# Down-projection of a Strassen-like FFN: weight sums on GpSimd instead of VectorE, a later operand load, and a plainer order of the closing steps

## The diff under test

The weight sums of the down-projection (`down_sums`, 32 operations of 128 x 768 or 128 x 640) move from VectorE's loop to GpSimd, in a loop of their own behind the pairs. On SyncE's queue, operand load 0 and the load of the residual quadrant C11 change places and move: both now come after the stores of pair 20. ScalarE makes the first two high parts of operand 0 ahead of the copy p5 of the last pair and not after it, and both engines make the parts of operand 1 within units 0 to 2 and not ahead of unit 0. The closing steps on VectorE are put in another order; in particular each diagonal now follows the accumulation that it preceded, and the last one follows six scalings of the second kind.

```diff
@@ SyncE
-            last = 7 * (UP_PAIRS - 1)
             for pair in range(UP_PAIRS - 1):
...
                 elif pair == UP_PAIRS - 2:
                     sp.wait_ge(tw_low, 5 * pair + 5)
                     row_load_down(0, 1, 0)
-                    sp.wait_ge(q_done, last + 1)
-                    down_operand_load(0)
                 gated_store(pair)
+            last = 7 * (UP_PAIRS - 1)
+            for p in range(4):
+                sp.wait_ge(h_out[p], H_OUT + 64)
             sp.wait_ge(tw_low, 5 * UP_PAIRS)
+            residual_load(C11)
+            sp.wait_ge(q_done, last + 1)
+            down_operand_load(0)
             sp.wait_ge(q_done, last + 3)
             for half in range(2):
                 row_load_down(0, 0, half)
             down_operand_load(1)
-            for p in range(4):
-                sp.wait_ge(h_out[p], H_OUT + 64)
-            residual_load(C11)
             sp.wait_ge(q_done, last + 5)
             residual_load(C21)
@@ ScalarE
                 elif more:
                     weights_high(n, "B")
+                else:
+                    for part_of in range(2):
+                        down_operand_high(0, part_of)
 
                 act.wait_ge(q_done, 7 * pair + 4)
                 if pair:
                     act.wait_ge(c22_done, pair)
                 part(p5, pair, "Z")
                 if pair == 0:
                     weights_high(1, "A")
-                elif not more:
-                    for part_of in range(2):
-                        down_operand_high(0, part_of)
...
             down_weights_high(2)
-            for part_of in range(3):
-                down_operand_high(1, part_of)
             for u in range(LAST_STEP):
                 if u + 3 < 2 * UNITS:
                     down_weights_high(u + 3)
-                if u >= 4 and u % 4 < 3:
+                if u % 4 < 3:
                     down_operand_high(u // 4 + 1, u % 4)
@@ VectorE
-            def down_sums(g, name, p):
...
-            for part_of in range(3):
-                down_operand_low(1, part_of)
             for u in range(LAST_STEP):
-                g, n = divmod(u, UNITS)
-                if n < 4:
-                    down_sums(g, "T3", n)
-                    down_sums(g, "T2", n)
-                if 8 <= n < 12:
-                    down_sums(g, "T4", n - 8)
-                if 13 <= n < 17:
-                    down_sums(g, "T1", n - 13)
                 if u + 3 < 2 * UNITS:
                     down_weights_low(u + 3)
-                if u >= 4 and u % 4 < 3:
+                if u % 4 < 3:
                     down_operand_low(u // 4 + 1, u % 4)
                 accumulate(u)
             down_weights_low(2 * UNITS - 1)
-            accumulate_part(0, 0)
-            nc.vector.memset(ps[:, 0, FIN_COLUMN:FIN_COLUMN + 11], 0.0).then_inc(fin_zero, 1)
-            accumulate_part(0, 1)
+            for p in range(3):
+                accumulate_part(0, p)
+                if p == 0:
+                    nc.vector.memset(ps[:, 0, FIN_COLUMN:FIN_COLUMN + 11], 0.0).then_inc(fin_zero, 1)
             final_diagonal(0)
-            accumulate_part(0, 2)
-            final_scale(0, 0)
             accumulate_part(0, 3)
-            final_scale(0, 1)
-            final_scale(0, 2)
-            accumulate_part(1, 0)
-            final_scale(0, 3)
-            final_scale(0, 4)
-            accumulate_part(1, 1)
-            final_scale(0, 5)
-            final_diagonal(1)
-            final_scale(0, 6)
-            accumulate_part(1, 2)
-            final_scale(0, 7)
-            final_scale(1, 0)
-            final_scale(1, 1)
-            accumulate_part(1, 3)
-            for t in range(2, 5):
+            for p in range(4):
+                for t in range(2 * p, 2 * p + 2):
+                    final_scale(0, t)
+                accumulate_part(1, p)
+                if p == 2:
+                    final_diagonal(1)
+            for t in range(KT):
                 final_scale(1, t)
-            final_diagonal(2)
-            for t in range(5, KT):
-                final_scale(1, t)
+                if t == 5:
+                    final_diagonal(2)
             for t in range(KT):
                 final_scale(2, t)
@@ GpSimd, behind the loop over the pairs
+            def down_sums(g, name, p):
+
+                b11, b12, b21, b22 = [d_rows[r][p // 2][:, p % 2, 0:DOWN_GROUPS[g] * P] for r in range(4)]
+                if name == "T3":
+                    for r in (1, 3):
+                        pool.wait_ge(row_in[r][p // 2], 16 * (OCTETS + g + 1))
+                    nc.gpsimd.tensor_tensor(b12, b22, b12, ALU.subtract).then_inc(dw_sum, 1)
+                elif name == "T2":
+                    pool.wait_ge(dw_low, UNITS * g + p + 1)
+                    pool.wait_ge(dw_sum, dw_sum_at(g, "T3", p))
+                    nc.gpsimd.tensor_tensor(b11, b12, b11, ALU.add).then_inc(dw_sum, 1)
+                elif name == "T4":
+                    pool.wait_ge(row_in[2][p // 2], 16 * (OCTETS + g + 1))
+                    pool.wait_ge(dw_low, UNITS * g + 8 + p + 1)
+                    pool.wait_ge(dw_sum, dw_sum_at(g, "T2", p))
+                    nc.gpsimd.tensor_tensor(b12, b21, b11, ALU.subtract).then_inc(dw_sum, 1)
+                else:
+                    pool.wait_ge(dw_low, UNITS * g + 4 + p + 1)
+                    pool.wait_ge(dw_sum, dw_sum_at(g, "T4", p))
+                    nc.gpsimd.tensor_tensor(b11, b22, b11, ALU.subtract).then_inc(dw_sum, 1)
+
+            for g in range(2):
+                for p in range(4):
+                    down_sums(g, "T3", p)
+                    down_sums(g, "T2", p)
+                for name in ("T4", "T1"):
+                    for p in range(4):
+                        down_sums(g, name, p)
```

## The program it belongs to

```python
def layer_forward(...):
    ...
    h = x + merged @ w_out
    g, u = jnp.split(rms_norm(h, norm_ffn_w) @ w_gate_up, 2, axis=-1)
    h = h + (jax.nn.silu(g) * u) @ w_down
    return h, new_state
...
y_prompt = rms_norm(hp, norm_final_w)
y_sample = rms_norm(hs, norm_final_w)
```

## Where the time went without the edit

| | value |
|---|---|
| median of 3 runs | 2036.56 us (2036.14 to 2037.2) |
| the profiled execution | 2036.56 us, span in the profile 2034.8 us |
| granted TensorE clock, mean | 0.987 of full speed |
| PE (TensorE matmul) busy | 1965.3 us, 97% |
| DVE (VectorE) busy | 1365.1 us, 67% |
| ACT (ScalarE) busy | 832.0 us, 41% |
| POOL (GpSimd) busy | 553.4 us, 27% |
| share of PE in the chain that ended last | 82% |
| PE idle time in the waits, 1640 us to the end | 1.2 us, once, for the diagonals of L2972 |

### One profiled run, no edit

How to read it: one execution, slowest core, us unless ns; L and a number is a source line. 1 busy time by engine, 2 the same in 40 slices (tenths; PEclk the granted TensorE clock), 3 DMA queues, 4 the chain that set the end, 5 groups by cost and what they waited for, 6 DMA issues and landing times.

```text
span 2034.8 us, 35900 instructions
## 1 busy us (share of the span) xinstructions
PE 1965.3 (97%) x14476; PEld 1898.1 (93%) x14476; DVE 1365.1 (67%) x2052; ACT 832.0 (41%) x1426; POOL 553.4 (27%) x438
## 2 busy tenths in 40 slices
PE   8989999999999989899999979999999999999998
PEld 8978888889989989899999979989999999999998
DVE  6567776765566546966668796765665656586676
ACT  5334545442222235455554424643333333343343
POOL 0110000001345434224142223044454444310012
PEclk9999999999999989999999989999999999999999
DMA  8311010142355465755755543123232222383322
GB/s 317 102 36 33 25 33 25 33 184 86 105 175 177 158 231 198 281 186 199 228 192 198 206 142 136 55 81 111 87 111 81 98 106 91 129 341 136 133 95 89
DMA packets 112725, 276.29 MB, mean 136 GB/s; under 512 B 13233, under 2 KB 29553, under 8 KB 106033
## 3 DMA queue, kind: packets, MB, share of 16 engines
q1 hardware_dynamic: 112560, 273.99, 38.5%
HBM read 188.79 MB, written 85.16 MB: 135 GB/s over the span
## 4 chain that ended last, share of the span: by engine, by line
PE 82%; DVE 11%; issue 2%; ACT 2%; DMA 1%; POOL 1%; SPq 0%; DVEq 0%; ACTq 0%; POOLq 0%
PE ps L1209 25%; PE ps L1210 24%; PE ps L1211 24%; PE ps L1402 1%; DVE tmp L2299 1%; DVE negmax L2521 1%; DVE t_lo L2292 1%; PE ps L1304 1%; DVE s_lo L2292 1%; PE ps L1310 1%; PE ps L1518 1%; DVE pt_lo L2292 1%; PE ps L1461 1%; PE ps L1465 1%; DMA xn_lo<-xn_spill 1%
## 5 line engine op out<-in xcount | busy, mean ns | idle before, releaser
L1209 PE MATMUL ps<-s_hi,t_hi 128*128 128x272 f32 x1344 | 393.1, 292 | 19.5 <-DVE s_lo L2292 18.5
L1210 PE MATMUL ps<-s_hi,t_lo 128*128 128x272 f32 x1344 | 391.0, 291 | 0.0
L1211 PE MATMUL ps<-s_lo,t_hi 128*128 128x272 f32 x1344 | 389.6, 290 | 0.0
L1209 PE MATMUL ps<-sx_hi,t_hi 128*128 128x272 f32 x1232 | 356.8, 290 | 0.5 <-issue 0.5
L1210 PE MATMUL ps<-sx_hi,t_lo 128*128 128x272 f32 x1232 | 356.7, 290 | 0.0
L1209 PEld LDWEIGHTS ps<-s_hi,t_hi 128*128 128x128 f32 x1344 | 257.0, 191 | 22.3 <-DVE s_lo L2292 14.5
L1210 PEld LDWEIGHTS ps<-s_hi,t_lo 128*128 128x128 f32 x1344 | 256.8, 191 | 0.0
L1211 PEld LDWEIGHTS ps<-s_lo,t_hi 128*128 128x128 f32 x1344 | 256.7, 191 | 0.0
L1211 PE MATMUL ps<-sx_lo,t_hi 128*128 128x272 f32 x880 | 255.3, 290 | 0.0
L1209 PEld LDWEIGHTS ps<-sx_hi,t_hi 128*128 128x128 f32 x1232 | 234.6, 190 | 0.7 <-issue 0.6
L1210 PEld LDWEIGHTS ps<-sx_hi,t_lo 128*128 128x128 f32 x1232 | 234.3, 190 | 0.0
(11 more groups left out here) (281 smaller groups left out, 4811.6 us busy)
## 6 DMA issues: line engine op xcount, KB each, us to landing
t_row<-in_weights SPq DMA_DIRECT2D x48, 512.0 KB, 5.5
s_raw<-s_x SPq DMA_DIRECT2D x21, 1088.0 KB, 5.6
w_stage<-in_weights SPq DMA_DIRECT2D x35, 512.0 KB, 3.8
s_y<-hg SPq DMA_DIRECT2D x44, 272.0 KB, 2.1
d_raw<-s_y SPq DMA_DIRECT2D x7, 1632.0 KB, 7.9
raw<-in_weights SPq DMA_DIRECT2D x22, 512.0 KB, 4.4
hg<-in_weights SPq DMA_DIRECT2D x22, 512.0 KB, 4.4
d_raw<-s_y SPq DMA_DIRECT2D x7, 1360.0 KB, 5.9
```

The source lines that it names most:

```text
L1209: nc.tensor.matmul(out, wh, xh, start=start, stop=False, skip_group_check=onto)
L1210: nc.tensor.matmul(out, wl, xh, start=False, stop=False, skip_group_check=onto)
L1211: return nc.tensor.matmul(out, wh, xl, start=False, stop=stop, skip_group_check=onto)
```

## Timing with the edit

The kernel now needs 0.77% more time.

The changed kernel took 2052.32 us (median of 4, 2051.01 to 2054.84) against 2036.85 us (median of 4) before: ratio 1.0077, 95% interval 1.0062 to 1.0092, so 15.5 us slower. The execution that was profiled is the fastest of it, 2048.32 us, with a span of 2046.5 us, 11.7 more than before. The work up to the last pair is the same; by the first copy of that pair (p1, at 1769.84 us before and 1767.73 after) this execution was 2.1 us ahead, so what the change did is 13.8 us here.

A forecast was written before the change was run, and what follows sets the result against it. TensorE was taken as the limit where the change acts. The time before plus turn, tail and GpSimd terms, 2036.6 + 3.4 + 4.4 + 0.5, gave 2044.9 us, range 2040.8 to 2049.5; slower was given 0.87.

The forecast's parts named there:

- GpSimd at 0.5 us: Down-projection sums on GpSimd: T3 and T2 of one unit take 4.6 us against TensorE's 4.5; 0.5 us for a late unit.
- VectorE's 28 us buy nothing: Down-projection: 32 weight sums, about 28 us, leaving VectorE for GpSimd gain nothing, as TensorE is the limit.
- VectorE keeps ahead: Down-projection: condition for the sums' move gaining nothing; no wait showed VectorE holding TensorE, whose only idle time was 1.2 us.
- The turn into the down-projection, 3.4 us: Last pair: operand load 0 lands near 1782.5, p5 ends near 1785.3, TensorE's sixth product stalls about 3.4 us.
- The closing steps, 4.4 us: Tail: first two diagonals behind their accumulations, +1.9 us each; six scalings ahead of the last, +0.6; 4.4 us longer.

## Looking back

### Why the prediction missed

The forecast was 2044.9 us with a range up to 2049.5, slower as it turned out; the kernel took 2052.3. It was the sum of three terms: 3.4 us at the turn into the down-projection, 4.4 us in the closing steps, 0.5 us for the sums on GpSimd.

**The main cause.** Two parts make most of the 15.5 us: the move of the 32 weight sums to GpSimd and the new closing order. Which is larger depends on what it is laid on. The sums cost 3.1 us alone, 7.6 us on top of the new load order (2040.2 to 2047.8), and with them alone put back the changed kernel took 2047.2 us, 5.1 us less; the closing order cost 6.4 us alone (2043.3) and 4.5 us as the last part (2047.8 to 2052.3). Each of these times has an interval of 2 to 3 us to either side, so which of the two parts is larger is not settled. What puts the time outside the forecast is the sums, for the closing order had been given 4.4 us and they 0.5.

While GpSimd runs a sum of two SBUF operands, VectorE's subtraction of two SBUF operands waits for its end, and the other way round: 1.97 us instead of 0.95 for weights, 2.92 instead of 1.28 for a part of operand 1; with the sums on VectorE the short times came back. So the two sums of a unit on GpSimd (T3 and T2) and VectorE's two subtractions form one chain of 5.4 us per unit, where TensorE needs 4.5, and TensorE waited 2.9 us at unit 4, the first that needs operand 1. The Trainium skill, page "SBUF — State Buffer", section "Who interferes with whom", has the rule: a VectorE instruction with two SBUF inputs contends with a GpSimd instruction that reads SBUF, and the later one blocks fully. The trace agrees, by the ends of the instructions and by the accumulation with one operand in PSUM, which stayed at 0.71 us under the sums.

**The step that failed: GpSimd at 0.5 us.** The prediction set the sum's own time (4.6 us for two, scaled from another GpSimd operation) against TensorE's 4.5 and gave 0.5 us for a late unit. It asked whether GpSimd would keep up, and not what GpSimd would do to VectorE's remaining work. The term measured 3.1 us alone, 5.1 us by taking it out, and 7.6 us on top of the new load order. The kernel before showed the sign already, at the end of the last pair, in its own timeline:

```profile
1784.30 2.29 POOL L3215 TENSOR_TENSOR u<-u,res_inv 128x544 f32<-128x544 f32 x1
...
1785.30 2.11 DVE L2292 TENSOR_TENSOR dw_lo<-d_row,dw_hi 128x768 fp32r<-128x768 f32 x1
...
1787.96 0.94 DVE L2292 TENSOR_TENSOR dw_lo<-d_row,dw_hi 128x768 fp32r<-128x768 f32 x1
...
1788.12 2.02 POOL L3217 TENSOR_TENSOR u<-u,res_inv 128x544 f32<-128x544 f32 x1 [1.53 <-DVE u L2912]
```

The same form of subtraction took 2.11 us behind a GpSimd operation that had begun first, and 0.94 us where it began first itself, 0.16 us ahead of the next one. That one then took 2.02 us, where the same line takes 1.36 elsewhere: the later of the two waits. A mean over the group hides it.

**The statement that VectorE's 28 us buy nothing** held: TensorE was the limit before, and nothing came back. Its condition, that VectorE keeps ahead, did not hold: VectorE did not even get freer (1365.1 us busy before, 1367.6 after, waits for GpSimd included), and its part of operand 1 came late.

**The turn into the down-projection, 3.4 us.** The forecast was that the later load of operand 0 makes ScalarE hold up p5, the third of its four copies of the last pair, and with it TensorE's sixth product of that pair. The wait was 2.5 to 3.4 us in the runs, and this part alone made the kernel 3.2 us slower (2040.2 us). Mechanism and size were right. In the changed kernel with the sums and the closing order kept, putting it back took the wait of 2.5 us away and gained only 1.2 us: the wait for operand 1 was 3.9 us and not 2.9, and the clock fell for longer in the closing steps of the execution that was profiled.

**The closing steps, 4.4 us.** The forecast was that each diagonal, now behind an accumulation that itself waits for TensorE's half-product, makes TensorE stand (1.9 us each for the first two), and that 0.6 us are added at the last. TensorE waited 2.3, 1.3 and 1.9 us for the three, where it had waited 1.2 us once, for the last: 2.3, 1.3 and 0.7 us more, 4.3 together. Where the clock stayed at its upper level, in the changed kernel with the sums put back on VectorE, the closing steps took 32.3 us, 4.4 more than before. Mechanism and size were right. As a time of its own the new order cost 6.4 us (2043.3 us), and 4.5 us as the last part of the whole; in the changed kernel the closing steps took 34.3 us, and the 2 us above 32.3 are TensorE at 1.2 GHz through most of 2017 to 2023.6 us.

**The clock was in no term.** After the 2.9 us wait at unit 4 TensorE ran at 1.2 GHz for 3.4 us, which cost about 1.5 us; with the stretch in the closing steps that is about 3.5 of the 13.8 us that the profiled execution lost. The Trainium skill, page "TensorE: Matmul & The Clock Gate", Part 1, tells of the same two levels, 1.2 and 2.4 GHz, by how busy the engine has been. The traces agree as to the levels: the granted clock is 0.50 in one kind of stretch and 1.00 in the other, with matmuls 0.227 and 0.125 us apart.

**What stays open.** The load order, the sums and the closing order alone cost 3.2, 3.1 and 6.4 us, 12.7 of 15.5, and taken out one at a time they give back 1.2, 5.1 and 4.5. Two couplings were seen. A wait taken away before the sums comes back in part at them (1.0 of 2.5 us), but the wait at them also varied by itself, 2.9 and 4.3 us in two kernels with the same code up to there, with whether the first sum began 0.3 us behind VectorE's subtractions or 0.3 us ahead of them. And the lower clock comes in some places in one execution and not in another (with the load order alone, single times ran from 2036.4 to 2044.0 us, at mean granted clocks of 0.985 to 0.989). How much each of the two makes was not separated. With the sums alone moved, only 1.1 us of the 3.1 are a wait of TensorE that is seen. That TensorE stays at the upper level through the closing steps before and not with the sums alone moved is seen, and not explained.

### What to carry to other kernels

Before work goes from VectorE to GpSimd, take VectorE's operations that remain beside it and look in the trace for the same form with GpSimd busy and idle: if it is longer under GpSimd, add both engines' times into one chain and set that against the engine that limits. Work taken off an engine that isn't the limit gains nothing, and it can cost where it delays what that engine still prepares. In a closing sequence, put what TensorE will wait for ahead of an operation that itself waits for TensorE.

### What the runs showed of the hardware

- A GpSimd sum 128 x 768 float32 out of SBUF took 1.83 us with VectorE idle beside it (at 1827.45 us in the changed kernel) and up to 2.92 us with VectorE's subtractions beside it. The 1.66 us for 512 columns that the forecast was scaled from was such a lengthened one: it ran beside a VectorE operation of two SBUF operands, itself 1.69 us instead of 0.72, and the same size also stands at 1.29 us in the kernel before.
- A wait can cost more than itself: behind a 3.4 us wait in the kernel with the sums put back, TensorE's granted clock was 0.50 over five microseconds:

```profile
1785.00:1790.00 5.00, 5.00 (x24) 5.00 (x23) 4.28 (x3) 2.37 (x3) 3.92 (x2) 0.50 0.98 400
1790.00:1795.00 5.00, 5.00 (x42) 5.00 (x41) 3.19 (x5) 0.93 (x2) 2.00 (x1) 0.99 0.22 64
```

  24 matmuls instead of 42 in 5 us is about 2 us more for a wait of 3.4 us. The length of the wait does not decide it in these traces: after the 2.5 us wait of the changed kernel's turn the clock stayed at 1.00 up to 1810 us, and after one of 2.5 us at the same place in another kernel (operand 1 ahead of unit 0 again) it was 0.50 from 1786 to 1788 us.
- The clock also fell with no wait at all ahead of it, behind 2.2 us of one-column matmuls (0.50 from 2017 us in the changed kernel), in a place where the kernel before kept 1.00 behind the same 2.2 us.
